# Router stage of a two-layer hybrid block: logits and sums of squares per token, taken straight from the residual

## The edit

The router's weights are multiplied by the norm's gain once per layer (`wr`). The residual itself and its squares are then the stationary operands, one block of 128 tokens at a time: a product with `wr` (16 columns) gives logits with tokens as rows, and a product with a column of ones gives the sum of squares in column 16 of the same rows. All of them add up in one bank that is zeroed ahead (32 products in place of 8 logits and 8 sums). ScalarE takes the root of 128x2 values, VectorE the reciprocal, and the sigmoid takes it as its scale; the transposes of the scores are gone. VectorE writes the residual times the gain (`scaled`) without the norm factor, and this is turned; the factor is applied when the tokens leave PSUM. The rounding of the last chunk moves behind the router on both engines, the zeroing of the four accumulator banks ahead of the last gather, and the first `keep_clock` (8 products) is gone while the second has 30 products in place of 12.

```diff
         chosen, softmax, gate, place = (part_of_small(TB * E) for _ in range(4))
-        score3 = R[2][:, 0:S].rearrange("p (b e) -> p b e", b=TB)[:, :, 0:E]
-        scores_T = sg[:, 0:S]
+        score = part_of_small(TB * E)
+        score3 = score.rearrange("p (b e) -> p b e", b=TB)
+        token_root, token_rstd = part_of_small(TB), part_of_small(TB)
+        ROUTE = R[JOB[CH_XO] % RB]
+        route_sums = ROUTE[:, 0:64].rearrange("p (b e) -> p b e", b=TB)
+        scaled = qk
         sel, keyed = part_of_small(TB * E), part_of_small(TB * E)
...
-                sp.wait_ge(s["normed"], l * 4 + 4)
+                sp.wait_ge(s["tok_T"], l * 4 + 4)
                 sp.dma_start(qk[:].rearrange("p (k t) -> p k t", k=KD), memT_d).then_inc(s["mem_in"], 16)
...
                         norm_sum(M[2][:, 0:S], l * 3 + 1, (c - CH_MIX - 1,) if c < CH_MIX + 3 else (2, 3))
-                    if c == CH_XO + 1:
-                        norm_sum(M[2][:, 0:S], l * 3 + 2, (0, 1))
                     if c == CH_XQ + 1:
...
-                norm_sum(M[2][:, 0:S], l * 3 + 2, (2, 3))
-                def logits(half_of_features):
-                    for k in range(half_of_features * 4, half_of_features * 4 + 4):
-                        m = mm(R[0][:, 0:S], glob[:, G_RT + k * E:G_RT + k * E + P], tmp[:, k * S:(k + 1) * S],
-                               start=k == 0, stop=k == KD - 1)
+                def route(i):
+                    pe.wait_ge(s["squares"], (l * 3 + 2) * 4 + i + 1)
+                    for k in (2 * i, 2 * i + 1):
+                        for b in range(TB):
+                            tokens = slice(k * S + b * P, k * S + b * P + P)
+                            mm(ROUTE[:, b * 32:b * 32 + E], xT[:, tokens], wr[:, k * E:(k + 1) * E],
+                               start=False, stop=False, skip_group_check=True)
+                            m = mm(ROUTE[:, b * 32 + E:b * 32 + E + 1], tmp[:, tokens], ones[:, 0:1],
+                                   start=False, stop=False, skip_group_check=True)
                     return m
...
                             m = nc.tensor.transpose(M[2 * b + half_of_features][:, q * P:(q + 1) * P],
-                                                    tmp[:, k * S + b * P:k * S + b * P + P], ident)
+                                                    scaled[:, k * S + b * P:k * S + b * P + P], ident)
                         m.then_inc(s["tok_T"], 1)
-                keep_clock(8)
-                pe.wait_ge(s["normed"], l * 4 + 2)
-                logits(0)
+                pe.wait_ge(s["router_ready"], l + 1)
+                pe.wait_ge(s["zeroed"], l + 1)
+                pe.wait_ge(s["squares"], (l * 3 + 2) * 4 + 1)
+                nothing = y_sum[1].bitcast(BF16)
+                mm(ROUTE[:, 0:64], nothing[:, 0:P], nothing[:, 0:64], start=True, stop=False, skip_group_check=True)
+                route(0)
+                route(1)
+                pe.wait_ge(s["scaled"], l * 4 + 2)
                 turn_tokens(0)
-                pe.wait_ge(s["normed"], l * 4 + 4)
-                logits(1).then_inc(s["logits"], 1)
+                route(2)
+                route(3).then_inc(s["routed"], 1)
+                pe.wait_ge(s["scaled"], l * 4 + 4)
                 turn_tokens(1)
-                pe.wait_ge(s["router_sig"], l + 1)
-                for b in range(TB):
-                    m = nc.tensor.transpose(R[2][:, b * P:(b + 1) * P], scores_T[:, b * P:(b + 1) * P], ident)
-                m.then_inc(s["score_turned"], 1)
-                keep_clock(12)
+                keep_clock(30)
                 pe.wait_ge(s["chosen"], l + 1)
-                mm(R[1][:, 0:2 * E], before, chosen, start=True, stop=False)
-                mm(R[1][:, E:2 * E], ones, chosen[:, 0:E], start=False, stop=True)
-                mm(R[1][:, 2 * E:3 * E], ones, chosen[:, 0:E], start=True, stop=False)
-                mm(R[1][:, 2 * E:3 * E], ones, chosen[:, E:2 * E], start=False, stop=True).then_inc(s["ranks"], 1)
+                mm(ROUTE[:, 0:2 * E], before, chosen, start=True, stop=False)
+                mm(ROUTE[:, E:2 * E], ones, chosen[:, 0:E], start=False, stop=True)
+                mm(ROUTE[:, 2 * E:3 * E], ones, chosen[:, 0:E], start=True, stop=False)
+                mm(ROUTE[:, 2 * E:3 * E], ones, chosen[:, E:2 * E], start=False, stop=True).then_inc(s["ranks"], 1)
...
+                        for bank_of_sums in ACC:
+                            mm(bank_of_sums[:], nothing[:, 0:P], nothing[:, 0:512], start=True, stop=False, skip_group_check=True)
                         pe.wait_ge(s["xg_ready"], first * 4 + 1)
                     gather(i, FIRST_GATHER_BANKS[i])
-                nothing = y_sum[1].bitcast(BF16)
-                for i in range(4):
-                    mm(ACC[i][:], nothing[:, 0:P], nothing[:, 0:512], start=True, stop=False, skip_group_check=True)
...
                         square(u - CH_MIX)
+                    if u == CH_XO:
+                        round_chunk(c, rounds)
                     if u >= CH_XO:
...
                         load_table(ACT.Sqrt)
-                    if u == DENSE - 1:
-                        norm_root(l, 2, M[2])
-                        load_table(ACT.Sigmoid)
-                    round_chunk(c, rounds)
+                    if u < CH_XO:
+                        round_chunk(c, rounds)
                     if u == 15:
...
                     act.wait_ge(s["tok_T"], l * 4 + n + 1)
-                    copy(a_hi[:, i * 512:(i + 1) * 512], M[i][:]).then_inc(s["tok_hi"], 1)
-                round_tokens(0, 0)
-                round_tokens(1, 2)
-                act.wait_ge(s["logits"], l + 1)
-                activate(scores_T, R[0][:, 0:S], ACT.Sigmoid).then_inc(s["router_sig"], 1)
+                    b = i // 2
+                    activate(a_hi[:, i * 512:(i + 1) * 512], M[i][:], ACT.Copy, scale=token_rstd[:, b:b + 1]).then_inc(s["tok_hi"], 1)
+                act.wait_ge(s["routed"], l + 1)
+                activate(token_root, route_sums[:, :, E], ACT.Sqrt, bias=eps).then_inc(s["route_root"], 1)
+                load_table(ACT.Sigmoid)
+                act.wait_ge(s["route_inverse"], l + 1)
+                for b in range(TB):
+                    m = activate(score[:, b * E:(b + 1) * E], route_sums[:, b, 0:E], ACT.Sigmoid, scale=token_rstd[:, b:b + 1])
+                m.then_inc(s["router_sig"], 1)
                 load_table(ACT.Silu)
-                round_tokens(2, 1)
-                round_tokens(3, 3)
+                for n, i in enumerate((0, 2, 1, 3)):
+                    round_tokens(n, i)
+                round_chunk(DENSE - 1 + AHEAD, rounds)
                 g0 = act.snap(l + pairs)
...
+                def scale_quarter(i):
+                    for k in (2 * i, 2 * i + 1):
+                        m = ve.tensor_scalar(scaled[:, k * S:(k + 1) * S], xT[:, k * S:(k + 1) * S], vcol(l, V_FFN + k), None, ALU.mult)
+                    m.then_inc(s["scaled"], 1)
                 for c in range(AHEAD, DENSE + AHEAD):
                     u = c - AHEAD
-                    dve.wait_ge(s["proj_done"], l * JOBS + JOB[u + 1])
+                    if u < DENSE - 1:
+                        dve.wait_ge(s["proj_done"], l * JOBS + JOB[u + 1])
                     if u == 0:
+                        g8 = vec[:, bass.ds(l * V_ALL + V_FFN, KD)].unsqueeze(2).broadcast_to([P, KD, E])
+                        ve.tensor_tensor(wr[:].rearrange("p (k e) -> p k e", k=KD),
+                                         glob[:, G_RT:G_RT + KD * E].rearrange("p (k e) -> p k e", k=KD), g8, ALU.mult
+                                         ).then_inc(s["router_ready"], 1)
                         ve.memset(zp[:].rearrange("p (c z) -> p c z", c=CB)[:, :, 0:TAPS - 1], 0.0)
...
                     if u >= CH_XO:
-                        add_to_x(JOB[u])
-                        add_to_x(JOB[u] + 1)
+                        for j in (JOB[u], JOB[u] + 1):
+                            if u == DENSE - 1:
+                                dve.wait_ge(s["proj_done"], l * JOBS + j + 1)
+                            add_to_x(j)
+                            if u > CH_XO:
+                                freed(dve, l, j)
+                                scale_quarter(j - JOB[CH_XO])
                     if u == CH_MIX + 3:
                         norm(l, 1, V_XATTN, link, "plain_ready", H_H2)
-                    if u == DENSE - 1:
-                        norm(l, 2, V_FFN, link, "normed")
-                    rest_of_chunk(c, base)
+                    if u < DENSE - 1:
+                        rest_of_chunk(c, base)
+                    if u == CH_XO:
+                        for j in (JOB[u], JOB[u] + 1):
+                            freed(dve, l, j)
+                            scale_quarter(j - JOB[u])
                     if u == 19:
...
                     q = slice(i * 512, (i + 1) * 512)
```

(34 more changed lines are left out.)

## The computation

```python
def _rmsnorm(x, g):
    xf = x.astype(jnp.float32)
    y = xf * lax.rsqrt(jnp.mean(xf * xf, axis=-1, keepdims=True) + EPS)
    return (y * g.astype(jnp.float32)).astype(x.dtype)

def _grouped_moe(h, w_router, b_router, w_gate, w_up, w_down):     # SEQ = 256 tokens, D_MODEL = 1024
    t = h.reshape(b * s, d)
    scores = jax.nn.sigmoid(t.astype(jnp.float32) @ w_router.astype(jnp.float32))
    sel = scores + b_router.astype(jnp.float32)
    grp = sel.reshape(-1, N_GROUPS, EXPERTS_PER_GROUP)
    grp_score = jnp.sum(lax.top_k(grp, TOP_K)[0], axis=-1)
    best_group = jnp.argmax(grp_score, axis=-1)
    in_group = (jnp.arange(N_EXPERTS) // EXPERTS_PER_GROUP)[None, :] == best_group[:, None]
    _, e_idx = lax.top_k(jnp.where(in_group, sel, -jnp.inf), TOP_K)
    w_sel = jnp.take_along_axis(scores, e_idx, axis=-1)
    w_sel = w_sel / jnp.sum(w_sel, axis=-1, keepdims=True)
    gates = jnp.sum(jax.nn.one_hot(e_idx, N_EXPERTS, dtype=jnp.float32) * w_sel[..., None], axis=1)
    for e in range(N_EXPERTS):
        he = jax.nn.silu(t @ w_gate[e]) * (t @ w_up[e])
        y = y + gates[:, e:e + 1] * (he @ w_down[e]).astype(jnp.float32)

for l in range(DEPTH):                                             # DEPTH = 2
    ...
    x = x + _cross_attention(_rmsnorm(x, norm_xattn_g[l]), _rmsnorm(mem, norm_mem_g[l]), ...)
    x = x + _grouped_moe(_rmsnorm(x, norm_ffn_g[l]), w_router, b_router, w_exp_gate[l], w_exp_up[l], w_exp_down[l])
```

## Baseline

| what | value |
|---|---|
| median of 3 runs | 1183.13 us (1182.92 to 1188.09) |
| the profiled execution | 1183.11 us, span 1181.3 us |
| busy share of the span | TensorE 94%, VectorE 83%, ScalarE 65% |
| mean granted TensorE clock | 0.987 of full speed |
| reciprocal of the root, 128x256 (L901) | 1.75 us, at 268.65 in layer one |
| writing the normed tokens (L905) | 8 instructions, 3.26 us, from 270.55 |
| logits (L473), 8 products | 32 instructions in two layers, 190 to 192 ns of weight load in the median |
| turning tokens (L482) | 8 transposes in 0.87 us in the chain |
| first expert product (L576) | starts at 292.13 in layer one |

### Profiler output for the unedited kernel

The page is one execution under the profiler, slowest core; times in us unless marked ns, Lnnn a source line. Parts: engine busy times, 40 slices in busy tenths (PEclk is TensorE's granted clock), DMA queues, the critical chain, the costliest instruction groups (busy, mean ns, idle before and its releaser), DMA issues.

```text
span 1181.3 us, 19894 instructions
## 1 busy us (share of the span) xinstructions
PE 1108.2 (94%) x6972; PEld 989.6 (84%) x6972; DVE 974.9 (83%) x1097; ACT 767.3 (65%) x827; POOL 0.2 (0%) x4
## 2 busy tenths in 40 slices
PE   5999999989999999899899999999999999999996
PEld 5999999888877778787689999998887877777875
DVE  6999966555899999999869997847558899999997
ACT  5634554543887888788644446546457788788875
POOL 0000000000000000000000000000000000000000
PEclk9999999998999999999899999999989999999999
DMA  8734544422799899989914454443229899989993
GB/s 321 263 132 166 179 149 179 162 82 72 287 336 348 332 356 357 363 334 350 356 71 175 144 179 167 158 176 143 75 107 336 337 353 350 365 333 358 357 343 134
DMA packets 40536, 289.01 MB, mean 245 GB/s; under 512 B 4496, under 2 KB 4752, under 8 KB 5648
## 3 DMA queue, kind: packets, MB, share of 16 engines
q1 hardware_dynamic: 40464, 288.09, 66.1%
HBM read 287.03 MB, written 1.05 MB: 244 GB/s over the span
## 4 chain that ended last, share of the span: by engine, by line
PE 69%; DMA 9%; DVE 8%; issue 7%; ACT 6%; SPq 0%; DVEq 0%; ACTq 0%
PE bank L349 10%; PE bank L351 10%; PE bank L350 10%; DMA raw<-experts_in 8%; PE bank L576 6%; PE bank L577 6%; PE bank L557 4%; DVE wlo L895 4%; PE bank L514 4%; PE bank L522 3%; PE bank L589 3%; PE bank L590 3%; ACT whi L630 2%; ACT L642 1%; DVE tmp L905 1%
## 5 line engine op out<-in xcount | busy, mean ns | idle before, releaser
L895 DVE TENSOR_TENSOR wlo<-raw,whi 128x2048 fp32r<-128x2048 f32 x268 | 608.2, 2288 | 116.9 <-ACT whi L630 114.6
L630 ACT ACTIVATE whi<-raw 128x2048 fp32r<-128x2048 f32 x268 | 509.9, 1912 | 101.0 <-DMA raw<-experts_in 35.3
L349 PE MATMUL bank<-a_hi,whi 128*128 128x256 f32 x960 | 277.0, 288 | 6.4 <-DVE a_lo L895 6.3
L351 PE MATMUL bank<-a_hi,wlo 128*128 128x256 f32 x960 | 271.6, 283 | 0.0
L350 PE MATMUL bank<-a_lo,whi 128*128 128x256 f32 x960 | 271.6, 283 | 0.0
L349 PEld LDWEIGHTS bank<-a_hi,whi 128*128 128x128 f32 x960 | 184.1, 192 | 10.5 <-DVE a_lo L895 9.0
L350 PEld LDWEIGHTS bank<-a_lo,whi 128*128 128x128 f32 x960 | 184.1, 192 | 1.2 <-issue 1.0
L351 PEld LDWEIGHTS bank<-a_hi,wlo 128*128 128x128 f32 x960 | 184.0, 192 | 0.0
L576 PE MATMUL bank<-whi,xg_odd 128*128 128x512 f32 x256 | 107.5, 420 | 9.8 <-ACT b_hi L630 9.8
L576 PE MATMUL bank<-whi,b_hi 128*128 128x512 f32 x256 | 107.8, 421 | 5.3 <-ACT xg_odd L630 5.3
L589 PE MATMUL bank<-whi,b_lo 128*128 128x512 f32 x256 | 110.8, 433 | 0.0
(11 more groups left out here) (191 smaller groups left out, 1493.5 us busy)
## 6 DMA issues: line engine op xcount, KB each, us to landing
raw<-experts_in SPq DMA_DIRECT2D x192, 1024.0 KB, 6.2
raw<-dense_in SPq DMA_DIRECT2D x76, 1024.0 KB, 4.9
qk<-mem_in SPq DMA_DIRECT2D x3, 1024.0 KB, 8.8
xT<-x_in SPq DMA_DIRECT2D x1, 1024.0 KB, 4.9
out<-tmp SPq DMA_DIRECT2D x4, 256.0 KB, 2.2
const<-constants_in SPq DMA_DIRECT2D x1, 730.5 KB, 6.3
const<-constants_in SPq DMA_DIRECT2D x1, 512.0 KB, 17.1
vec<-vectors_in SPq DMA_DIRECT2D x1, 282.0 KB, 6.3
```

Of the source, the lines that this page charges most:

```text
L349: mm(out, hi[:, w], src[0][:, x], start=k == 0, stop=False)
L351: m = mm(out, lo[:, w], src[0][:, x], start=False, stop=k == rows - 1)
L630: return activate(out, src, ACT.Copy)
L895: return ve.tensor_tensor(out, src, hi.bitcast(F32), ALU.subtract)
```

## Measured

The kernel now needs 1.4% more time.

The changed kernel took 1202.51 us (median of 4 runs, 1200.23 to 1205.46); the kernel before took 1185.61 us (4 runs) beside it. The ratio is 1.0135, with a 95% interval of 1.0083 to 1.0188: slower by 1.35%. Ratios leave out a run more than 1.5% above the fastest of its kernel; there is one, of 1212.56 us. The profiled execution has a span of 1199.6 us, against 1181.3 before.

A forecast was written before the change was run, and what follows sets the result against it. Between the last dense product and the first expert product only the router's chain was taken to set the time, counted once per layer. About 3 us a layer gave 1189, a fallen clock 1199; 1192 us was set between, range 1182 to 1203.

The forecast's parts named there:

- the two cases: Router stage of both layers: 1189 us if the clock stays full, 1199 us if it falls in the narrow products.
- the second case: Clock falls in the router's narrow products: they, transposes and first fillers take twice as long, ranks 7 to 9 us late, 1199.
- the 1 to 1.6 us a layer: Behind the ranks: four instead of two token corrections before the third gather, and the last gather's copy no longer hidden.
- A sign of it: Profile before: the clock was 0.50 during the gathers, after a stretch with narrow ranks products and idle time.
- The expected gain: Router's choice of experts: scores at about 273.2, choice at 278.4, nearly 5 us earlier than before, if the clock stays full.
- The way to no loss: Gathers and first expert products: long fillers keep the clock full, giving back the half-speed part of 5.97 us; time 1182.

## Review

### Why the prediction was near at one step and low in the sum

**The main cause: TensorE reached the ranks long after the experts were chosen, because 30 filler products stood ahead of them in its order.** (The ranks are the four products that rank the tokens of each expert, the choice is VectorE's chain that picks the experts, and fillers are `keep_clock` products, whose output nobody reads.) The changed kernel was 1.35% slower (1202.51 us beside 1185.61). Measured from a fixed memory clear ahead of each router to the last of the first pair's 32 expert products with the high parts of the gate and up weights, where the clock is full again in every kernel, its two layers lost 16.9 us. The choice was ready at 284.67 us in layer one and the ranks started at 293.05. With 11 fillers in place of 30, and nothing else changed, the ranks came 8.2 us sooner in both layers, 10.6 of the 16.9 us were gone at that product, and the ratio to the kernel before fell from 1.0135 to 1.0049. The opposite test agrees: the kernel before with 30 fillers in place of 12 lost 14.9 us to that product and had a ratio of 1.011.

**The second cause: the clock.** The prediction said that 32 products with 16 or 1 columns would cost 7.0 us at full clock, that TensorE would then have fillers for 12.9 us, and that the ranks would come 1.7 us late with a full clock and 7 to 9 us late if the clock fell in the narrow products. It fell, to 0.50, 2.9 and 2.7 us into them, and the ranks came 8.1 us late in both layers (38.30 us after the memory clear, against 30.21 and 30.19). The two causes act in one line. The clock made the products ahead of the fillers an estimated 5.5 us longer (14.7 us against 9.2 us, worked out from a run that held the clock at 1.00 with 16 added products of 256 columns), and the fillers themselves took 13.94 us in the chain of waits instead of 12.9; the filler count then turned this into lateness, as the choice itself was ready just when it had been before (29.73 us after the clear, against 29.97). By the same estimate 30 fillers behind a held clock would have made the ranks only some 1.6 us late, near the 1.7 us of the prediction; no run held the clock with 30 fillers, so this share of the clock is worked out and not measured. The Trainium skill says of the clock, in "TensorE: Matmul & The Clock Gate", section "What's actually happening": "the default state is throttled, and activity releases the throttle." The trace agrees: without any fillers the clock stayed at 0.50 through 5.46 us of idle time and most of the gathers; with 30 it was back at 1.00 within 3 us of their start. The fall itself came while TensorE was 100% busy with the narrow products.

**The step that failed** is the last one, the weight of the two cases. The prediction priced 1189 us with a full clock and 1199 with a fallen one and set 1192 between them. The traces show the second case in both layers, so the sum should have stood at 1199 or above. Its number looks better than it was: 1199 is twice 8 us over the 1183.13 us it started from, and leaves out the 1 to 1.6 us a layer that the prediction had itself put behind the ranks; with them it says 1201 to 1202. Measured, 16.9 us lie between the medians: twice 8.1 us for the ranks, and 0.3 us a layer behind them. The range given, 1182 to 1203, held the 1202.51 us only just. A sign of it, which the prediction named, had been in the profile before: there the clock fell to 0.50 3.1 and 4.2 us after the first of the four narrow ranks products. But 0.74 us of idle time and gathers of 128 columns stood there too, so that profile alone couldn't say which of them mattered.

**The expected gain went into the clock.** The prediction saw the choice nearly 5 us earlier than before, if the clock stayed full. It came 0.2 us earlier in layer one and at the same time in layer two. That the clock decides this shows in the eight traced layers of the changed kernel with 30, 11 or no fillers and no wide products added: where it fell 2.4 us into the narrow products the choice came 30.20 us after the memory clear, at 2.9 us 29.71 to 29.77, and at 3.5 us 29.17 and 29.22. The root, the reciprocal, the normed write and the turned scores did leave the chain, but the narrow products at half clock took their place.

**The gathers.** The prediction put 1 to 1.6 us a layer on the four token corrections behind the one-hot and on the copy that the zeroing no longer hides. From the ranks to the first expert product it took 9.81 us in both layers, against 8.95 and 8.13: 0.9 and 1.7 us more, though the clock was better there than before (1.00 for the first gathers). Both parts are seen: the third gather comes after 0.64 us of idle time for a correction, and the first expert product 0.98 us for the copy. At the last of the first pair's 32 products with high parts only 0.3 us a layer were left of this, because the clock was back at 1.00 at the first expert product and before the change was not: the term was real, but a gain of the clock that the prediction hadn't put against it in this case took most of it away. With 11 fillers and the zeroing put back behind the last gather, the choice was followed by the first expert product 1.5 us sooner in each layer than with 11 fillers alone, and 0.4 us of the 16.9 were left at that later product. The rest of that gain, some 3 us, is clock that came back sooner, and whether the order of the zeroing causes it isn't shown.

**The way to no loss** that the prediction named, a clock held through the gathers by the long fillers, was half true. With 30 fillers the clock was 1.00 in the first gathers, but 0.55 already in the stretch from 298 to 300 us, before the first expert product. In the kernel before with 30 fillers it gave nothing back: the ranks came 7.6 us later in both layers, and the last of the first pair's 32 products 7.5 and 7.4 us later.

What stays open: whether the changed kernel with fitting fillers and the late zeroing beats the kernel before. Up to the last of the first pair's 32 products it is as long as before within 0.4 us, and it has one run only.

### What to carry to other kernels

Filler work that holds a clock is a delay line in an engine that works in order: count it against the wait that it covers, again after each change that shortens or moves this wait, since an engine that shows 100% busy hides the overrun. A chain made shorter in data and columns isn't shorter in time if its many narrow products cost as much each as these (0.22 us) and the clock falls among them; look at the granted clock by stretch before and after such a change. When a stage is measured by itself, put its end where the clock is full again in both kernels: the first expert product made 11 fillers look 2.2 us better in the sum than the 32nd did. When an independent piece (here the zeroing) covers a copy, moving it ahead lays the copy bare.

### What the runs showed of the hardware that was not expected

- The clock fell 2.4 to 3.5 us after the first narrow product, in eight layers of four kernels, although TensorE showed 100% busy all the time. With one 256-column product behind each four narrow ones it fell after 9.5 and 10.9 us, with one behind each two it stayed at 1.00 through 16.1 us of such work.
- A pair of products with 16 and 1 columns took 0.44 us at a clock of 1.00 (0.24 and 0.21 in the chain of waits) and 0.85 us at 0.50: going from 16 columns to 1 saves next to nothing, and still the time doubles with the half clock.
- Fillers were worth less than thought. None at all instead of 11 cost 3.0 us in the two stages up to the first expert product, 0.5 us up to the last of the first pair's 32 products, and no difference that could be seen in the total (ratios 1.0052 and 1.0049).
